# One more narrow group, smaller gather batches, and another order of loads and activation halves in a mixture-of-experts tail

## What was changed

G1 goes from 9 to 10, so that one more down group is narrow. The early slots' element gathers go out in batches of 12 rather than 32: two batches are issued ahead of the first row gather, the others between row gathers. SLOTS2 is spread anew over the groups. SyncE issues `load_down` for a unit in that unit's own step, no longer one step ahead, so that it comes after the `gl` load of the step before. In VectorE's `down_group` the call of `act_low` moves from behind `gate` to the end of the unit.

```diff
--- before.py
+++ after.py
@@ -54,11 +54,11 @@
 
 
 TE = TD - P
-G1 = 9
+G1 = 10
 G2 = GROUPS_D - G1
 J1 = 8 * G1
 FIRST_COPIES = N_PLAIN // 4
-BATCH1 = 32
+BATCH1 = 12
 
 
 def _counts(total, *parts):
@@ -72,14 +72,14 @@
 
 
 SLOTS1 = _counts(SLOTS, (3, N_UP - N_PLAIN - 8 + 4), (2, 4))
-BATCHES1 = _counts(SLOTS, (BATCH1, SLOTS // BATCH1))
+BATCHES1 = _counts(SLOTS, (BATCH1, SLOTS // BATCH1), (SLOTS % BATCH1, 1))
 
 
 def _up_count(pairs):
     return 16 * pairs + 16 * min(pairs, N_PLAIN // 2)
 
 
-SLOTS2 = _counts(SLOTS, (7, G1 - 1), (11, G2 - 1), (6, 1))
+SLOTS2 = _counts(SLOTS, (7, G1 - 1), (12, G2 - 1), (5, 1))
 NB1 = len(BATCHES1)
 ALL_BATCHES = BATCHES1 + SLOTS2
 
@@ -407,15 +407,14 @@
                 sp.dma_start(raw[:, v % 2, :], a["stream"][U_DOWN + 8 * g + 4 * (v % 2) + v // 2])\
                     .then_inc(raw_in[v % 2], 16)
 
-            load_down(0, 0)
-            load_up(7)
-            load_down(0, 1)
-            load_down(0, 2)
             for g in range(GROUPS_D - 1):
                 for v in range(8):
-                    u = 8 * g + v + 1
-                    if u > 2:
-                        load_down(u // 8, u % 8)
+                    if g or v not in (1, 2):
+                        load_down(g, v)
+                    if g == 0 and v == 0:
+                        load_up(7)
+                        load_down(0, 1)
+                        load_down(0, 2)
                     if v == 0:
 
                         sp.wait_ge(proj_done, O_UP + N_UP)
@@ -427,7 +426,7 @@
                     sp.wait_ge(up_out[v % 2], _up_count(4 * g + v // 2 + 5))
                     nt_ = TD if g + 1 >= G1 else TE
                     sp.dma_start(gl[:, v % 2, 0:nt_], up_d[8 * g + 8 + v, :, 0:nt_]).then_inc(up_in[v % 2], 16)
-            for v in range(1, 8):
+            for v in range(8):
                 load_down(GROUPS_D - 1, v)
 
             def store(done, c0, c1, n):
@@ -2065,7 +2064,6 @@
                         dve.wait_ge(gn_in, 16 * g + 16)
                     dve.wait_ge(up_in[v % 2], 64 + 64 * g + 16 * (v // 2) + 16)
                     gate((g + 1) % 2, v, 8 * g + 8 + v, g + 1 >= G1)
-                    act_low(g % 2, v, 8 * g + 8 + v, g + 1 >= G1)
                     if g == G1 and v == 3:
                         add_gathered(0, TE)
                         dve.wait_ge(acct_free, 4)
@@ -2079,6 +2077,7 @@
                         weights(g - 1)
                     for s in range(s0 + size * v // 8, s0 + size * (v + 1) // 8):
                         weigh(s, False)
+                    act_low(g % 2, v, 8 * g + 8 + v, g + 1 >= G1)
 
             dve.tensor_scalar(zero_r[:], ident[:], 0.0, None, ALU.mult)
             for b in range(2):
```

## What the kernel has to compute

```python
def peer(h, w_query, key1, key2, expert_u, expert_v):     # t: 512 tokens x 2048
    ...                                                   # 8 heads x 16 experts chosen for every token
    def block(args):
        tb, eb, gb = args
        u = jnp.take(expert_u, eb, axis=0)
        act = jax.nn.gelu(jnp.einsum('ted,td->te', u, tb)) * gb
        vv = jnp.take(expert_v, eb, axis=0)
        return jnp.einsum('te,ted->td', act, vv)
```

## Baseline

| | before |
|---|---|
| median of 3 runs | 3970.31 us (3967.25 to 3970.84) |
| the profiled execution: its own time, and its span | 3970.31 us, 3968.6 us |
| PE busy | 3808.4 us (96%) |
| DVE busy | 2701.2 us (68%) |
| ACT busy | 1217.5 us (31%) |
| POOL busy | 1413.1 us (36%) |
| granted TensorE clock, mean | 0.987 |

### One profiled run, no edit

How to read it: one execution, slowest core, us unless ns; L and a number is a source line. 1 busy time by engine, 2 the same in 40 slices (tenths; PEclk the granted TensorE clock), 3 DMA queues, 4 the chain that set the end, 5 groups by cost and what they waited for, 6 DMA issues and landing times.

```text
span 3968.6 us, 53057 instructions
## 1 busy us (share of the span) xinstructions
PE 3808.4 (96%) x19109; PEld 3268.7 (82%) x19109; DVE 2701.2 (68%) x3547; ACT 1217.5 (31%) x1299; POOL 1413.1 (36%) x918
## 2 busy tenths in 40 slices
PE   8999999999999999999999999999998999899996
PEld 5888777787788788888888887777888999899996
DVE  7665888559532755454767675777884788788884
ACT  4333222344222322222333332222223333322222
POOL 1100000332211344545000055887543555455552
PEclk9999999999999999999999999999999999999998
DMA  4565555665753555455777777777877999889983
GB/s 171 190 219 165 164 166 169 220 219 174 242 205 117 183 173 184 166 186 188 233 252 256 252 249 247 262 265 251 303 259 279 346 359 359 342 315 345 347 335 128
DMA packets 271114, 941.21 MB, mean 237 GB/s; under 512 B 37073, under 2 KB 83169, under 8 KB 193913
## 3 DMA queue, kind: packets, MB, share of 16 engines
q1 hardware_dynamic: 93776, 446.73, 31.3%
q0 software_dynamic: 71072, 283.37, 20.2%
q10 hardware_dynamic: 106176, 210.00, 16.8%
HBM read 893.10 MB, written 238.31 MB: 285 GB/s over the span
## 4 chain that ended last, share of the span: by engine, by line
PE 54%; DVE 10%; POOL 5%; DMA 5%; issue 3%; ACT 2%; SPq 0%; ACTq 0%; DVEq 0%; POOLq 0%
PE mm L2126 13%; PE mm L2127 13%; PE mm L2128 13%; DVE wlo L1232 3%; DVE acc L2027 3%; DMA raw<-stream 3%; POOL gv L702 2%; PE pv L2126 2%; PE pv L2128 2%; PE pv L2127 2%; POOL el L695 2%; PE sc L2126 1%; PE sc L2127 1%; PE sc L2128 1%; ACT whi L781 1%
## 5 line engine op out<-in xcount | busy, mean ns | idle before, releaser
L1232 DVE TENSOR_TENSOR wlo<-raw,whi 128x2048 fp32r<-128x2048 f32 x329 | 756.3, 2299 | 473.7 <-ACT whi L781 456.7
L781 ACT ACTIVATE whi<-raw 128x2048 fp32r<-128x2048 f32 x378 | 723.4, 1914 | 414.5 <-issue 192.8
L2126 PE MATMUL mm<-t_hi,whi 128*128 128x512 f32 x2048 | 805.0, 393 | 35.2 <-DVE wlo L1232 31.5
L2127 PE MATMUL mm<-t_lo,whi 128*128 128x512 f32 x2048 | 800.7, 391 | 0.0
L2128 PE MATMUL mm<-t_hi,wlo 128*128 128x512 f32 x2048 | 800.1, 391 | 0.0
L2027 DVE SCALAR_TENSOR_TENSOR acc<-gv,ac,acc 128x2048 f32<-128x2048 f32 x254 | 596.4, 2348 | 84.9 <-DMA gv<-ev_d,idx_v 76.1
L2126 PEld LDWEIGHTS mm<-t_hi,whi 128*128 128x128 f32 x2048 | 386.3, 189 | 124.4 <-issue 26.2
L2128 PEld LDWEIGHTS mm<-t_hi,wlo 128*128 128x128 f32 x2048 | 386.1, 189 | 81.0
L2127 PEld LDWEIGHTS mm<-t_lo,whi 128*128 128x128 f32 x2048 | 386.6, 189 | 77.1
L739 POOL DMA_INDIRECT gv<-ev_d,idx_v x128 | 297.7, 2326 | 396.1 <-DVE acc L2027 340.0
L2126 PE MATMUL mm<-hn_hi,whi 128*128 128x512 f32 x960 | 379.0, 395 | 8.0 <-DVE wlo L1232 8.0
(11 more groups left out here) (476 smaller groups left out, 7346.7 us busy)
## 6 DMA issues: line engine op xcount, KB each, us to landing
raw<-stream SPq DMA_DIRECT2D x380, 1024.0 KB, 5.1
ev_d<-stream ACTq DMA_DIRECT2D x128, 1024.0 KB, 6.5
up_d<-sgl ACTq DMA_DIRECT2D x128, 256.0 KB, 2.8
g_d<-gst ACTq DMA_DIRECT2D x12, 2048.0 KB, 11.5
spill<-stage ACTq DMA_DIRECT2D x44, 256.0 KB, 2.1
gg<-g_d SPq DMA_DIRECT2D x7, 1536.0 KB, 16.2
gl<-up_d SPq DMA_DIRECT2D x56, 192.0 KB
gl<-up_d SPq DMA_DIRECT2D x72, 128.0 KB
```

What stands on the lines that cost most here:

```text
L781: act.activation(whi[:, k, :], raw[:, k, :], ACT.Copy).then_inc(hi_done, 1)
L1232: dve.tensor_tensor(wlo[:, k, :], raw[:, k, :], whi[:, k, :].bitcast(F32), ALU.subtract)\
L2126: pe.matmul(out, lh, rh, start=start, stop=False)
L2127: pe.matmul(out, lh, rl, start=False, stop=False)
```

## Forecast, written ahead of the run

The prediction took the load order as the largest term, closing a loop over two units of 6.15 us each. Its terms, -16.5 + 16 + 40 + 10, gave about +50 us; it forecast 4022 us, between 3980 and 4062.

## Timing with the edit

Slower: a run takes 3.8% more time than it did.

The changed kernel takes 4118.6 us (4117.06 to 4122.15, 3 runs) against 3970.31: a ratio of 1.0378, 95% interval 1.0354 to 1.0401. The profiled execution has a span of 4119.7 us against 3968.6.

The account below looks back on a forecast made before the run.

Parts of the forecast that it names:

- the loop: Down stages: weight load queues behind gl, which waits for act_low; load to issue takes 12.3 us for two units, 6.15 each.
- Early gather, +16 us: Before the narrow groups: the smaller batch moves 40 element gathers into the loop; 13 units at 1.2 us more, +16 us.
- One group from wide to narrow, -16.5 us: Down stage: one group moves from 66.5 us (wide) to 50 us (narrow), -16.5 us on PE's path.
- Narrow groups, +40 us: Narrow down stage: the new load order makes units 6.15 + 0.6 = 6.75 us against 6.25, over 80 units: +40 us.
- the load's 5.0 us in the loop: Narrow down stage: the weight load was taken as 5.0 us of the 12.3 us loop over two units.
- some 5 us a group for the weight load behind the gate load: Down stage: the weight load behind gg, already 3.85 us late, moves one unit nearer its use: about 5 us a group.
- Wide groups, +10 us: Wide down stage: it has more slack, so the new load order costs only 2 us a group, +10 us.
- The rival, loads that land in well under 5 us once gl goes ahead: Down stages: the loop does not close, the wide group saved outweighs the early loss, 3955 us; chance of faster 0.11.

## Looking back

### Why the prediction was wrong: the loop was seen and undersized

The kernel became slower, as was forecast, but by 148 us rather than about 50, outside the stated range of 3980 to 4062 us.

**The cause.** In the changed kernel the load of a weight unit is issued behind a small load of up values (gl), which waits for VectorE's act_low, and act_low now comes last in VectorE's unit. So load, high half on ScalarE, low half, weigh step and act_low on VectorE, and the next load form a ring that serves two units (there are two buffers), and its length, not TensorE, sets the pace: 15.5 us for two narrow units in the trace (3256.68 to 3272.16 us), where TensorE needs 11.5 when it never waits (5.75 us a unit, with few gathered rows and the old orders). With the order of loads alone put back the kernel took 3977.2 us, with act_low alone put back 4012.8, with both put back 3979.5, and with both new orders 4118.6. The move of act_low costs nothing by itself (3977.2 against 3979.5), the new order of loads 33 us by itself; the other 106 us need both.

**Early gather, +16 us: the size came out.** The prediction took 4 us a slot from GpSimd's row of the profile while it issues two gathers a slot, and charged 40 more such slots. The trace shows the narrow groups starting 16.4 us later, and GpSimd still issuing 49 instructions in the 100 us from 2800, where it had come down to 29. No run changes the batch alone, and with G1 at 10 these gathers also fetch more rows, so the split between the two is not shown.

**One group from wide to narrow, -16.5 us: too large.** With the two orders put back and only the sizes changed, the narrow and wide groups together gained 9.8 us, and TensorE started wide units every 8.70 us instead of 8.32 in the middle of the wide groups. The same change put 12 slots instead of 11 on most wide groups, which is the likely reason; no run separates it.

**Narrow groups, +40 us: the step that failed is the load's 5.0 us in the loop.** The prediction added up load 5.0, high half 1.91, VectorE's unit 5.0 and issue 0.4 to 12.3 us for two units. The two orders cost 82 us there (628.7 us against 546.4 with both put back). The 5.0 us were the median of a stretch of the kernel before in which a load starts right after the low half and the row gather comes later, after the weigh step. Under the change both start at the end of the weigh step, and the load takes a median of 6.9 us to its landing, counted as the 5.0 were, and 7.4 us until ScalarE starts on it. Two units then take 15.5 us in the ring above, or 2 x 7.38 on average. In the same trace loads without a row gather beside them landed after 4.89 us, loads with one after 7.05. With seven of eight gathered rows left out the load took 5.06 us, the unit 6.34, and the two orders cost 44 us in the narrow groups (543.2 against 498.9 with few rows in the old orders). That this is close to the 40 that was forecast is in part luck: the prediction went from 6.25 to 6.75 us a unit, that pair of runs from 5.75 to 6.34. The 6.25 is not TensorE's pace but a mean that contains its waits (94.08 of 100 us busy).

The prediction also charged some 5 us a group for the weight load behind the gate load. With act_low put back, so that only the new order of loads was left, the ten narrow groups lost 33 us, 3.3 a group, and the wide ones nothing.

The Trainium skill, "DMA: Bandwidth & Descriptors", section "Queues, rings and completion order", says that each DMA engine takes turns between the queues that have work, packet by packet. The trace fits this, as a load beside a gather of another queue takes 2.3 us longer until ScalarE starts on it (7.4 against 5.06), but shows no single turn.

**Wide groups, +10 us: the second step that failed, not worked out as a loop.** The prediction gave 2 us a group, because a wide unit leaves TensorE more time. But VectorE's unit is longer too: every second one has four additions to the residual and often two weigh steps, 9.80 us in the trace. 9.30 us of load, 1.95 of high half, 9.80 and 0.4 of issue make the 21.5 us measured for two units, against 16.6 at TensorE's pace. The two orders cost 62 us here (500.6 against 438.4); this is the largest error of all terms.

**The rival, loads that land in well under 5 us once gl goes ahead: not seen.** The gl load ahead did not shorten them: 5.06 us until ScalarE starts, in the narrow groups, even with few rows. Its 3955 us do not follow from the prediction's own terms either: 16 us lost early and 16.5 gained by the group leave 3970. The forecast of 4022 us is 2 us above its own sum.

What stays open: how the 33 us of the new load order by itself split between the weight load queued behind the gate load (once a group) and the shorter lead of every other load, and how far a load and a gather have to be apart not to lengthen each other.

### What to carry to other kernels

Before a load is moved behind another wait in a queue's program order, follow the ring that it closes (free buffer, load, convert, consume, the wait that releases the next load) in each stage, with the longest variant of each unit, and divide by the number of buffers. Take the load's duration for the moment at which it will start, not from a median of other moments: if the event that releases it also releases another transfer, add that transfer. A lower DMA share after a change (0.92 to 0.77 here) is no relief: the loads that started late set the pace all the same.

### What the runs showed of the hardware that was not expected

A 1 MB weight load took 5.06 us to ScalarE's start when a row gather mostly without data was released beside it, and 7.4 us when that gather brought 1 MB (6.15 and 8.9 us in the wide stage). Gathering seven of eight rows less saved 61 us even in the old order, where loads and gathers start at different times, so the two kinds of transfer were in each other's way there as well. A longer load by itself cost nothing: with only the order of loads put back the median load of the narrow groups took 6.9 us to land, as in the changed kernel, and the kernel took 3977.2 us.
